# Attention's values beside columns of ones: output and softmax sum from one 128x128 product

## The chip, the cores and the metric

The kernel runs on the eight cores of one Trainium2 chip, one program on all of them, each with tokens of its own. The metric is the device time of the slowest core in microseconds, as the median of several executions. The engines of a core are TensorE (matmuls; PE in the profile, its weight loads PEld), VectorE (DVE), ScalarE (ACT), GpSimd (POOL) and SyncE (SP). TensorE's two clocks are 1.2 and 2.4 GHz.

## What is computed

Four layers over 12,288 tokens of width 1024, 1536 tokens to a core. Layers 0 and 2 are attention, layers 1 and 3 a convolution module; each is followed by a squared-ReLU MLP, and every part has a norm with shift, scale and gate. The change touches attention alone:

```python
def na_context(h, w_qkv, w_o):          # 16 heads of 64
    q, k, v = jnp.split(h @ w_qkv, 3, axis=-1)
    s = jnp.einsum('bqhd,bkhd->bhqk', q, k) * (HEAD_DIM ** -0.5)
    p = jax.nn.softmax(s, axis=-1)
    o = jnp.einsum('bhqk,bkhd->bqhd', p, v)
    return o @ w_o, k, v
# na_latent: the same over a window of 8 rows x 16 columns of the 16x64 grid,
# with a relative position bias, and over 256 cached context keys:
#    p = softmax(concatenate([s_loc + bias, s_ctx]))
#    o = p_loc @ v_loc + p_ctx @ v_ctx
```

## The kernel before

A planner in Python (`make_plan`) writes out by hand, for each engine, the order of all its instructions; every producer raises a semaphore and every consumer waits for a count. So an engine's queue is fixed, and an instruction that waits holds up all that is behind it on its engine.

Activations are kept transposed: features on the 128 partitions, tokens along them. A head pair `hp` (8 of them) fills 128 partitions, head 0 (`par` 0) on partitions 0 to 63 and head 1 on 64 to 127. The core's queries are cut in six blocks of 256. A block of the first four (the sampled grid) is a unit of three or four steps: one step `ctx` over the cached keys and two or three steps `own` over chunks of 128 keys of its rows, with bias. Blocks 4 and 5 (prompts) are units of one step `pair`. So a head pair has 16 steps, an attention 128.

A step has these instructions:

- `scores` (line 978, TensorE): keys times queries, the array as two halves of 64 rows (64*128 in the profile), into two PSUM banks, one per head
- `biased` (line 1289, VectorE), for `own` steps only: adds the bias table, from PSUM to a buffer; this frees the score banks
- `probs` (lines 1137, 1143, 1146, ScalarE): the exponential, to `pT` in bf16; for `ctx` and `pair` steps it reads PSUM itself and frees the banks
- `pv` (lines 1006 and 1009, TensorE): for each key chunk two matmuls of values times probabilities, head 0 into partitions 0 to 63 and head 1 into 64 to 127 of columns 0 to 255 of a bank, then two of ones times probabilities into the same halves of columns 256 to 511. Each has 64 stationary columns (128*64 in the profile)

At a unit's end come `sumln` (line 1154, ScalarE), the logarithm of the sums, `recip` (line 1159, ScalarE), the exponential of minus that, and `att_out` (line 1297, VectorE), which multiplies the output by it, casts to bf16 and writes `oT`; this frees the unit's bank. Units take banks 4 and 5 in turn.

The loop runs over k = 1, 3, 5, ... A turn of it puts on the queues: scores of steps k+1 and k+2; values of k-2 and k-1; on ScalarE one `probs` (the one without bias first), then the `sumln` and `recip` of units that ended, then the other `probs`; on VectorE the bias of k+1 and k+2, then `att_out`; and then some matmuls of a stream (line 945) that fills TensorE: projections of the next head pairs in head pairs 0 to 6 (nine matmuls of 512 columns a turn in 0 to 3, five or six in 4 to 6), output projections late in head pair 7. Their results leave PSUM over VectorE (`q_out`, line 1222; `staged`, line 1274). Keys and values go to four staging buffers, from where SyncE stores them and GpSimd casts them to bf16 (`k_out`, line 1374; `v_out`, line 1380). A staging buffer is taken again when its cast and its store are done.

Weights come in pieces of 1024 KB (as bf16) through a ring of three buffers, loaded by GpSimd's queue (line 1368) as each piece is dropped. GpSimd's queue also has the loads of bias tables, cached keys (`ck`) and cached values (`cv`). In the first attention, pieces of the conditioning weights (`ada`, line 908) are used between the turns.

## Time and profile before

| | |
|---|---|
| median of 3 runs | 2648.57 us (2647.95 to 2648.62) |
| span of the profiled execution, slowest core (core 2) | 2643.4 us |
| spans of the eight cores in it | 2614.9 to 2643.4 us |
| TensorE busy | 89% |
| VectorE, ScalarE, GpSimd busy | 43%, 39%, 8% |

The profiled execution has no device time of its own beside its span; the median of the runs lies 5.2 us above the span. A span counts from the first to the last instruction of a core. Busy times of TensorE are modelled: a matmul's duration contains its latency, and matmuls overlap, so distances from start to start tell more than durations.

### The profile page before, as it was taken

How to read it: one execution, taken by the hardware profiler on the slowest of the kernel's cores; microseconds unless marked ns; L12 is line 12 of the kernel's file. 1: busy time of each engine (PE TensorE's matmuls, PEld its weight loads, DVE VectorE, ACT ScalarE, POOL GpSimd, SP SyncE). 2: the span in 40 equal slices, each digit the busy share in tenths (PEclk: the TensorE clock that was granted, in tenths of full speed). 3: DMA queues.
4: the chain of work that ended last, by engine and by line, in shares of the span. 5: the costliest groups of instructions: out<-in, count | busy, mean ns of one | idle time of the engine just before them, and what ended most of it. 6: DMA issues, size and time to landing. Idle time of an engine off the chain costs nothing.

```text
span 2643.4 us, 42112 instructions; the slowest of 8 cores (2614.9 to 2643.4 us)
## 1 busy us (share of the span) xinstructions
PE 2362.7 (89%) x15723; PEld 1131.1 (43%) x15952; DVE 1136.7 (43%) x1710; ACT 1023.3 (39%) x1529; POOL 224.0 (8%) x311
## 2 busy tenths in 40 slices
PE   2798879999989878999979997899998997899997
PEld 1344434444434433444434544344443453344443
DVE  1466654323235555323235776432333564532323
ACT  2455763103143555203243677430223446620324
POOL 1111100000000031000002110000000003000000
PEclk9899999999999989999999999899999997999998
DMA  8755504555423205655424441255550420222222
GB/s 164 173 119 119 119 15 76 101 101 101 93 40 63 58 1 84 120 98 100 80 38 122 110 101 31 38 101 101 100 93 16 92 60 1 46 51 48 48 48 96
DMA packets 75445, 209.29 MB, mean 79 GB/s; under 512 B 6768, under 2 KB 17136, under 8 KB 75248
## 3 DMA queue, kind: packets, MB, share of 16 engines
q0 software_dynamic: 46544, 165.76, 35.0%
q1 hardware_dynamic: 28704, 40.83, 4.6%
q8 instruction: 132, 2.16, 0.3%
q14 instruction: 65, 0.53, 0.1%
HBM read 329.59 MB, written 31.46 MB: 137 GB/s over the span
## 4 chain that ended last, share of the span: by engine, by line
PE 77%; issue 6%; DVE 6%; ACT 5%; DMA 5%; SPq 0%; DVEq 0%; ACTq 0%; POOL 0%; POOLq 0%
PE ps L896 56%; PE ps L945 10%; DMA ring<-wall 4%; PE ps L1026 3%; PE ps L978 2%; DVE scr L1250 2%; DVE scr L1289 2%; PE ps L919 2%; PE ps L1006 1%; PE ps L908 1%; DMA xTs<-xT 1%; PE ps L1009 1%; ACT hTs L1118 1%; DVE xTs L1259 1%; PE ps L1061 1%
## 5 line engine op out<-in xcount | busy, mean ns | idle before, releaser
L896 PE MATMUL ps<-hTs,ring 128*128 128x512 bf16 x4076 | 922.4, 385 | 50.8 <-DVE scr L1250 21.6
L896 PE MATMUL ps<-big,ring 128*128 128x512 bf16 x3010 | 684.1, 383 | 26.0 <-DVE scr L1250 20.9
L896 PEld LDWEIGHTS ps<-hTs,ring 128*128 128x128 bf16 x4160 | 408.4, 99 | 549.8 <-issue 81.6
L1127 ACT ACTIVATE big<-ps 128x512 f32<-128x512 f32 x384 | 228.3, 596 | 784.1 <-PE ps L896 778.0
L1259 DVE SCALAR_TENSOR_TENSOR xTs<-ps,mod,xTs 128x512 f32<-128x512 f32 x288 | 214.4, 750 | 634.8 <-PE ps L896 570.8
L896 PEld LDWEIGHTS ps<-big,ring 128*128 128x128 bf16 x3072 | 301.6, 99 | 389.3 <-issue 39.0
L1265 DVE TENSOR_TENSOR big<-big 128x512 bf16<-128x512 f32 x384 | 265.2, 692 | 425.4 <-ACT big L1127 425.4
L1082 ACT ACTIVATE scr<-xTs 128x512 bf16<-128x512 f32 x200 | 122.3, 625 | 409.2 <-DVE xTs L1259 358.6
L1368 POOL DMA_DIRECT2D ring<-wall x140 | 100.3, 717 | 1800.6 <-PE ps L896 1224.6
L1289 DVE SCALAR_TENSOR_TENSOR scr<-ps,vecs_s,scr 128x512 f32<-128x512 f32 (+1 forms) x320 | 194.8, 663 | 39.8 <-PE ps L978 39.1
L945 PE MATMUL ps<-hTs,ring 128*128 128x512 bf16 x729 | 181.8, 390 | 24.1 <-DVE scr L1250 7.4
L1137 ACT ACTIVATE scr<-scr 128x1024 bf16<-128x1024 f32 (+1 forms) x160 | 147.0, 919 | 108.6 <-DVE scr L1289 108.6
L1250 DVE TENSOR_TENSOR scr<-xTs,ps 128x512 f32<-128x512 f32 x216 | 139.3, 684 | 44.3 <-ACT ps L1103 41.5
L1118 ACT ACTIVATE hTs<-scr,mod,coef 128x512 bf16<-128x512 f32 x192 | 139.4, 801 | 30.1 <-DVE scr L1250 30.1
L919 PE MATMUL ps<-scr,onesb 128*128 128x512 bf16 x190 | 73.3, 402 | 65.2 <-ACT scr L1082 64.8
L1006 PE MATMUL ps<-scr,big 128*64 128x256 bf16 (+3 forms) x1024 | 117.4, 273 | 2.4 <-ACT scr L1137 0.9
L945 PEld LDWEIGHTS ps<-hTs,ring 128*128 128x128 bf16 x768 | 69.5, 99 | 109.9 <-issue 43.6
L1009 PE MATMUL ps<-scr,onesb 128*64 128x256 bf16 (+3 forms) x1024 | 112.6, 267 | 0.0
L945 PE MATMUL ps<-big,ring 128*128 128x512 bf16 x374 | 96.3, 404 | 15.4 <-ACT scr L1082 13.5
L1026 PE MATMUL ps<-scr 128*32 128x384 bf16 x1632 | 97.5, 333 | 6.9 <-DVE scr L1327 3.5
L945 PE MATMUL ps<-ring,hTs 128*128 128x512 bf16 x362 | 92.1, 398 | 12.5 <-DMA ring<-wall 7.0
L978 PE MATMUL ps<-big 64*128 64x256 bf16 (+3 forms) x1024 | 81.6, 266 | 23.7 <-DVE scr L1289 12.6
(72 smaller groups left out, 1436.4 us busy)
## 6 DMA issues: line engine op xcount, KB each, us to landing
ring<-wall POOLq DMA_DIRECT2D x140, 1024.0 KB, 9.3
kTo<-big SPq DMA_DIRECT2D x48, 256.0 KB, 3.6
vo<-big SPq DMA_DIRECT2D x48, 256.0 KB, 2.7
scr<-tabs POOLq DMA_DIRECT2D x16, 736.0 KB, 7.7
scr<-big SPq DMA_DIRECT2D x128, 54.0 KB, 3.0
yT<-scr SPq DMA_DIRECT2D x24, 256.0 KB, 2.2
xTs<-xT POOLq DMA_DIRECT2D x2, 2048.0 KB, 29.1
xTs<-xT SPq DMA_DIRECT2D x1, 2048.0 KB, 29.8
```

Source lines behind the costliest of these rows:

```text
L896: ins = e.matmul(ps[b], lhsT=wv[:, kc, fc * fw:(fc + 1) * fw], rhs=src[:, kc, t * 512:(t + 1) * 512], start=(kc == 0), stop=(kc == nk - 1))
L945: ins = e.matmul(ps[b], lhsT=lhsT, rhs=rhs, start=(kc == 0), stop=(kc == 7))
L1006: e.matmul(ps[b][64 * par:64 * par + 64, c0:c0 + n], lhsT=src[:, c, h * 64:(h + 1) * 64], rhs=pt[:, par, o:o + n], start=first, stop=True, ...
L1009: ins = e.matmul(ps[b][64 * par:64 * par + 64, 256 + c0:256 + c0 + n], lhsT=ones_b[:, 0:64], rhs=pt[:, par, o:o + n], start=False, stop=Tr ...
L1026: ins = e.matmul(ps[b][32 * q:32 * q + 32, 0:NTAU], lhsT=wt[(4 * ch + q) % NWT][:, o:o + 32], rhs=s4[:, 4 * cl + q, :, d:d + 64], start=(d ...
L1118: e.activation(out=hT[:, c, t * 512:(t + 1) * 512], in_=ntmp[m % 3][:, :], func=AF.Identity, scale=coefs[l % 2][:, k, c, s_:s_ + 1], bias= ...
L1127: e.activation(out=relu_t[u % 3][:, :], in_=ps[b], func=AF.Relu).then_inc(sems["relu"], 1)
L1137: e.activation(out=pT[k % 4][:, :, 0:n], in_=zb[z % 2][:, :, 0:n], func=AF.Exp).then_inc(sems["probs"], 1)
L1250: e.tensor_tensor(out=ntmp[m % 3][:, :], in0=xs(c, t), in1=ps[b], op=ALU.mult).then_inc(sems["norm_mul"], 1)
L1259: e.scalar_tensor_tensor(out=out, in0=in0, scalar=mods[l % 2][:, g0 + fch, s_:s_ + 1], in1=out, op0=ALU.mult, op1=ALU.add).then_inc(sems[" ...
L1265: e.tensor_tensor(out=hid[:, (j % 4) * 4 + fc, t * 512:(t + 1) * 512], in0=relu_t[u % 3][:, :], in1=relu_t[u % 3][:, :], op=ALU.mult).then ...
L1289: e.scalar_tensor_tensor(out=zb[z % 2][:, :, o:o + n], in0=two[:, :, o:o + n], scalar=V("gate", 1, c * 4 + blk), in1=tab[hp % 2][:, :, o0: ...
```

## The change

The cast values `Vb` and the cached values `cvb` get a layout of 192 columns per head pair: 64 of head 0, 64 of ones, 64 of head 1. A stationary operand of 128 columns at offset 0 is then head 0's values and the ones, at offset 64 the ones and head 1's values. One matmul per head and key chunk gives output and sums together, on opposite halves of the partitions; head 0 in columns 0 to 255 of the bank, head 1 in columns 256 to 511. The products of `ones_b` are gone. The logarithm and the final multiplication are done once per head, over 64 partitions; the reciprocal stays one instruction. The ones of `Vb` are filled by GpSimd, twice per attention; those of the cached values come from the host in the input. `Vb` becomes two buffers, for head pairs 0 to 3 and 4 to 7, and shares memory with the part of `oT` that is written later. The space for GpSimd's DMA descriptors is set to 8192 bytes per partition, and the cast of the values becomes two instructions.

```diff
+        for j in range(2):
+            p.add("pool", "head_ones", "head_ones", (i, j), ("products", p.count["products"]) if l else None)
...
-            p.add("act", "recip", "sumln", key, k, st)
+            for par in range(2):
+                p.add("act", "recip", "sumln", key + (par,), k, st)
             p.add("act", "recip", "recip", (i, st["hp"], st["blk"]), st)
...
-            p.freed[st["bank"]] = p.add("dve", "att_out", "att_out", (i, st["hp"], st["blk"]), st)
+            key = (i, st["hp"], st["blk"])
+            for par in range(2):
+                p.freed[st["bank"]] = p.add("dve", "att_out", "att_out", key + (par,), st)
+            at[("att_out",) + key] = p.freed[st["bank"]]
...
-    nc = bass.Bass("TRN2", target_bir_lowering=False)
+    nc = bass.Bass("TRN2", target_bir_lowering=False, dynamic_dma_scratch_size=8192)
...
-    cv_d = nc.dram_tensor("cv", [2, 256, D], F32, kind="ExternalInput").ap()
+    cv_d = nc.dram_tensor("cv", [2, 256, 1536], F32, kind="ExternalInput").ap()
...
-    Vb = cut(big, 0, 12 * 2048, BF16).rearrange("p (b f) -> p b f", b=12)
-    oT = cut(big, 24576, 8 * TOK * 2, BF16).rearrange("p (c t) -> p c t", c=8)
+    oT = cut(big, 0, 8 * TOK * 2, BF16).rearrange("p (c t) -> p c t", c=8)
+    Vb = [cut(big, 12288 + 18432 * n, 18432, BF16).rearrange("p (b f) -> p b f", b=12) for n in range(2)]
...
-                    src = cvb if st["kind"] == "ctx" else Vb
+                    v, o1 = (cvb, hp * 192) if st["kind"] == "ctx" else (Vb[hp // 4], hp % 4 * 192)
                     for par in range(2):
-                        h = 2 * hp + par
-                        e.matmul(ps[b][64 * par:64 * par + 64, c0:c0 + n], lhsT=src[:, c, h * 64:(h + 1) * 64],
-                                 rhs=pt[:, par, o:o + n], start=first, stop=True, skip_group_check=True)
-                    for par in range(2):
-                        ins = e.matmul(ps[b][64 * par:64 * par + 64, 256 + c0:256 + c0 + n],
-                                       lhsT=ones_b[:, 0:64], rhs=pt[:, par, o:o + n], start=False, stop=True,
+                        o0 = 256 * par + c0
+                        ins = e.matmul(ps[b][:, o0:o0 + n], lhsT=v[:, c, o1 + 64 * par:o1 + 64 * par + 128],
+                                       rhs=pt[:, par, o:o + n], start=first and par == 0, stop=True,
                                        skip_group_check=True)
...
-                e.activation(out=rcp[st["bank"] % 2][:, :], in_=ps[st["bank"]][:, 256:512],
+                o, s0 = 64 * par, 64 - 64 * par
+                e.activation(out=rcp[st["bank"] % 2][o:o + 64, :],
+                             in_=ps[st["bank"]][s0:s0 + 64, 256 * par:256 * par + 256],
                              func=AF.Ln).then_inc(sems["recip"], 1)
...
-                e.tensor_tensor(out=oT[:, hp, blk * 256:(blk + 1) * 256], in0=ps[st["bank"]][:, 0:256],
-                                in1=rcp[st["bank"] % 2][:, :], op=ALU.mult).then_inc(sems["att_out"], 1)
+                e.tensor_tensor(out=oT[o:o + 64, hp, blk * 256:(blk + 1) * 256],
+                                in0=ps[st["bank"]][o:o + 64, 256 * par:256 * par + 256],
+                                in1=rcp[st["bank"] % 2][o:o + 64, :], op=ALU.mult).then_inc(sems["att_out"], 1)
...
-                e.tensor_copy(out=Vb[:, blk, j * 512:(j + 1) * 512], in_=stg[s % 4][:, :]).then_inc(
-                    sems["kv_cast"], 1)
+                v = Vb[j][:, blk, :].rearrange("p (n f) -> p n f", f=64)
+                for par in range(2):
+                    ins = e.tensor_copy(out=v[:, 2 * par::3, :],
+                                        in_=stg[s % 4][:, :].rearrange("p (n e f) -> p n e f", e=2, f=64)[:, :, par, :])
+                ins.then_inc(sems["kv_cast"], 1)
...
+            elif kind == "head_ones":
+                if job[2]:
+                    w.wait_ge(*job[2])
+                v = Vb[key[1]].rearrange("p b (n f) -> p (b n) f", f=64)
+                e.memset(v[:, 1::3, :], 1.0).then_inc(sems["head_ones"], 1)
```

## Rows read from the trace of the kernel before

**Rows 1.** The page of the slowest core: span, engine shares, chain that ended last.

```profile
span 2643.4 us, 42112 instructions; the slowest of 8 cores (2614.9 to 2643.4 us)
...
PE 2362.7 (89%) x15723; PEld 1131.1 (43%) x15952; DVE 1136.7 (43%) x1710; ACT 1023.3 (39%) x1529; POOL 224.0 (8%) x311
...
PE 77%; issue 6%; DVE 6%; ACT 5%; DMA 5%; SPq 0%; DVEq 0%; ACTq 0%; POOL 0%; POOLq 0%
```

**Rows 2.** Groups by line: count, busy us and mean ns, idle before by releaser.

```profile
L1006 PE MATMUL ps<-scr,big 128*64 128x256 bf16 (+3 forms) x1024 | 117.4, 273 | 2.4 <-ACT scr L1137 0.9 <-DVE big L1297 0.6
L1009 PE MATMUL ps<-scr,onesb 128*64 128x256 bf16 (+3 forms) x1024 | 112.6, 267 | 0.0
...
L908 PEld LDWEIGHTS ps<-scond,ring 128*128 128x128 bf16 x1536 | 45.5, 97 | 29.3 <-issue 19.7
L1297 DVE TENSOR_TENSOR big<-ps,scr 128x256 bf16<-128x256 f32 x96 | 40.8, 425 | 61.7 <-ACT scr L1159 61.4
```

**Rows 3.** Windows of the second attention: stretch, us, busy by engine (x), PEclk, DMA.

```profile
1420.90:1448.90 28.00, 27.30 (x260) 14.82 (x264) 20.02 (x35) 18.16 (x29) 5.05 (x8) 1.00 0.32 86
1529.80:1554.90 25.10, 22.75 (x237) 12.34 (x240) 18.44 (x33) 18.25 (x28) 3.23 (x5) 1.00 0.50 104
1601.90:1617.90 16.00, 11.89 (x108) 6.51 (x109) 8.46 (x16) 12.92 (x21) 0.72 (x1) 0.79 0.38 68
```

The busy columns are TensorE, its weight loads, VectorE, ScalarE and GpSimd.

**Rows 4.** TensorE's timeline, second attention: start us, us, line, count.

```profile
1446.34 0.28 PE L1006 MATMUL ps<-scr,big 128*64 128x256 bf16 x2
1446.45 0.28 PE L1009 MATMUL ps<-scr,onesb 128*64 128x256 bf16 x2
...
1450.25 0.28 PE L1009 MATMUL ps<-scr,onesb 128*64 128x256 bf16 x2
1450.46 2.12 PE L945 MATMUL ps<-hTs,ring 128*128 128x512 bf16 x9
1452.51 0.50 PE L978 MATMUL ps<-big 64*128 64x128 bf16 x6
```

**Rows 5.** ScalarE's timeline over the same two turns.

```profile
1446.61 1.11 ACT L1143 ACTIVATE scr<-ps,vecs_s 128x1024 bf16<-128x1024 f32 x1 [0.74 <-PE ps L1009]
1447.62 0.38 ACT L1154 ACTIVATE scr<-ps 128x256 f32<-128x256 f32 x1
1448.09 0.42 ACT L1159 ACTIVATE scr<-scr 128x256 f32<-128x256 f32 x1
```

**Rows 6.** VectorE's timeline over the same two turns.

```profile
1445.02 0.43 DVE L1297 TENSOR_TENSOR big<-ps,scr 128x256 bf16<-128x256 f32 x1 [0.36 <-ACT scr L1159]
1445.36 0.68 DVE L1222 TENSOR_SCALAR big<-ps 128x512 bf16<-128x512 f32 x1
...
1448.60 0.43 DVE L1297 TENSOR_TENSOR big<-ps,scr 128x256 bf16<-128x256 f32 x1 [0.65 <-ACT scr L1159]
1449.02 0.69 DVE L1274 COPY big<-ps 128x512 f32<-128x512 f32 x1
1449.62 2.84 DVE L1289 SCALAR_TENSOR_TENSOR scr<-ps,vecs_s,scr 128x512 f32<-128x512 f32 x5
```

**Rows 7.** TensorE's timeline in the first attention.

```profile
232.91 0.97 PE L908 MATMUL ps<-scond,ring 128*128 128x2 bf16 x32 [4.37 <-DMA ring<-wall]
```

**Rows 8.** Timelines of ScalarE and VectorE in head pair 7, second attention.

```profile
1612.28 0.37 ACT L1154 ACTIVATE scr<-ps 128x256 f32<-128x256 f32 x1
...
1610.54 0.42 DVE L1297 TENSOR_TENSOR big<-ps,scr 128x256 bf16<-128x256 f32 x1 [0.64 <-ACT scr L1159]
1610.88 1.40 DVE L1289 SCALAR_TENSOR_TENSOR scr<-ps,vecs_s,scr 128x512 f32<-128x512 f32 x2
```

**Rows 9.** GpSimd's fills by line, its first cast, and VectorE's fifth staging copy.

```profile
L1416 POOL MEMSET big<- 128x192 bf16 x8 | 1.8, 284 | 0.0
...
1385.53 0.60 POOL L1374 CAST big<-big 128x512 bf16<-128x512 f32 x1 [7.56 <-DVE big L1274]
...
1393.33 0.69 DVE L1274 COPY big<-ps 128x512 f32<-128x512 f32 x1 [1.03 <-PE ps L945]
```

More of the change, by code:

```diff
@@ L820, in build_program @@
     ring = [nc.alloc_sbuf_tensor(f"ring{i}", [128, 4096], BF16) for i in range(3)]
-    big = nc.alloc_sbuf_tensor("big", [128, 77824], U8)
+    big = nc.alloc_sbuf_tensor("big", [128, 79872], U8)
     scr = nc.alloc_sbuf_tensor("scr", [128, 30208], U8)
@@ L851, in build_program @@
     ckT = cut(big, 69632, 4096, BF16).rearrange("p (c k) -> p c k", c=8)
-    cvb = cut(big, 73728, 4096, BF16).rearrange("p (c f) -> p c f", c=2)
+    cvb = cut(big, 73728, 6144, BF16).rearrange("p (c f) -> p c f", c=2)
     pT = [cut(scr, int(2048 * n), 2048, BF16).rearrange("p (h q) -> p h q", h=2) for n in (0, 1, 2, 13.75)]
@@ L985, in tensor_program @@
                 w.wait_ge(*at["probs", i, kk])
+                w.wait_ge(*at["head_ones", i, 1])
                 if freed:
@@ L1147, in scalar_program @@
             elif kind == "sumln":
-                i, hp, blk = key
+                i, hp, blk, par = key
                 k, st = job[2:]
@@ L1151, in scalar_program @@
                 w.wait_ge(*at["normed", 2 * i, 0, 7, 2])
-                if ("recip_before",) + key in slot:
-                    w.wait_ge(*at[slot[("recip_before",) + key]])
-                e.activation(out=rcp[st["bank"] % 2][:, :], in_=ps[st["bank"]][:, 256:512],
+                if ("recip_before", i, hp, blk) in slot:
+                    w.wait_ge(*at[slot["recip_before", i, hp, blk]])
+                o, s0 = 64 * par, 64 - 64 * par
+                e.activation(out=rcp[st["bank"] % 2][o:o + 64, :],
+                             in_=ps[st["bank"]][s0:s0 + 64, 256 * par:256 * par + 256],
                              func=AF.Ln).then_inc(sems["recip"], 1)
@@ L1157, in scalar_program @@
                 st = job[2]
-                w.wait_ge(*at[("sumln",) + key])
+                w.wait_ge(*at[("sumln",) + key + (1,)])
                 e.activation(out=rcp[st["bank"] % 2][:, :], in_=rcp[st["bank"] % 2][:, :], func=AF.Exp,
@@ L1293, in vector_program @@
             elif kind == "att_out":
-                i, hp, blk = key
+                i, hp, blk, par = key
                 st = job[2]
+                o = 64 * par
                 w.wait_ge(*at["recip", i, hp, blk])
-                e.tensor_tensor(out=oT[:, hp, blk * 256:(blk + 1) * 256], in0=ps[st["bank"]][:, 0:256],
-                                in1=rcp[st["bank"] % 2][:, :], op=ALU.mult).then_inc(sems["att_out"], 1)
+                e.tensor_tensor(out=oT[o:o + 64, hp, blk * 256:(blk + 1) * 256],
+                                in0=ps[st["bank"]][o:o + 64, 256 * par:256 * par + 256],
+                                in1=rcp[st["bank"] % 2][o:o + 64, :], op=ALU.mult).then_inc(sems["att_out"], 1)
             elif kind == "glu":
@@ L1505, with beside_ones @@
     zeros_ck = np.zeros((2, D, 256), np.float32)
-    zeros_cv = np.zeros((2, 256, D), np.float32)
+    def beside_ones(cv):
+        t = np.ones((2, 256, 8, 3, 64), np.float32)
+        t[:, :, :, 0::2] = cv.reshape(2, 256, 8, 2, 64)
+        return t.reshape(2, 256, 1536)
+    zeros_cv = beside_ones(np.zeros((2, 256, D), np.float32))
     tabs, no_tabs = build_tabs(inp["rpb"].reshape(2, 8, 2, 15, 31)), build_tabs(None)
@@ L1520 @@
             m["ckT"] = np.ascontiguousarray(ck.transpose(0, 2, 1)).astype(np.float32)
-            m["cv"] = np.ascontiguousarray(inp["cache_v"][sb].reshape(2, 256, D)).astype(np.float32)
+            m["cv"] = beside_ones(np.asarray(inp["cache_v"][sb], np.float32))
         else:
```

## The prediction, made before the changed kernel ran

> **What bounds the kernel now.** I read the page's engine shares and its chain first: TensorE is busy 89% of the span and holds 77% of the chain that ended last, VectorE and ScalarE hold 6% and 5% [rows 1]. Then the groups by line, for the products of attention's values: 1024 matmuls against the values (line 1006) and 1024 against the ones (line 1009), and per block of 256 queries one logarithm (line 1154), one reciprocal (line 1159) and one multiplication (line 1297, 96 in all) [rows 2]. The means there (about 270 ns) are latencies, not the time that one takes from TensorE. So then the timeline, for the distance from start to start, and the windows, for who bounds which part.
>
> The windows split attention in three parts [rows 3]. For head pairs 0 to 3 (28.0 us for 16 steps) TensorE is busy 27.3 us: it is full. For head pairs 4 to 6 (25.1 us) fewer projection products fill in, TensorE is busy 22.8 us, and it waits at several places. At the start of head pair 7 (16 us) there are no projections left, and ScalarE is busiest (12.9 us, TensorE 11.9 at a mean clock of 0.79).
>
> **What the change takes from TensorE.** The four matmuls of one key chunk become two. The timeline shows them in pairs: two of line 1006 at 1446.34, the next pair 0.11 us later, and so on [rows 4]. The two of a pair have one row because they start together, on the two column halves of the array. Two pairs take 0.22 us; afterwards two matmuls over all 128 columns take 256 columns each one after the other, which by the same 0.11 us is 0.22 us again. The columns that stream through the array are the same in number. The halved number of matmuls is worth nothing by this.
>
> What does go is a change of the array's shape. From the last pair (1450.25) to the next projection (1450.46) there are 0.21 us in place of 0.11: 0.10 us for going from 128*64 to 128*128 [rows 4]. Afterwards both are 128*128. The scores stay 64*128, so the switches into and out of them stay. Of the 64 turns of the loop per attention (a turn is two steps), some 61 have projections behind the values: 122 x 0.10 = 12.2 us over both attentions, if nothing else holds TensorE.
>
> The Trainium skill (TensorEngine Tiling (Array Packing), Instruction Overhead) says that a matmul costs some 60 cycles however few columns it has; 25 ns at 2.4 GHz for each of 1024 matmuls fewer is an estimate of 26 us gained. I don't take it, since the trace has the two of a pair on one start, and 32 matmuls of 2 columns in 0.97 us (line 908) [rows 2, 7].
>
> **Weights.** The stationary operand becomes 128 columns wide, one load for each 0.11 us. The nearest row is line 908, where each matmul has a load of 128x128 and 32 of them end in 0.97 us, 0.03 us each [rows 7]. So loads fit under 0.11 us: cost 0. If they did not overlap at all, 1024 x 0.10 us (line 908's loads have a mean of 97 ns [rows 2]) would be +100 us; that is the far bound.
>
> The Trainium skill (TensorE: Matmul & The Clock Gate, The mechanism) has weight loads overlap running matmuls only where the row groups differ. Here they don't, which would give the +100 us; line 908 speaks against it.
>
> **What ScalarE and VectorE get.** A head's sums now stand on the other half of the partitions than its output, and in other columns, so the logarithm and the final multiplication are made twice, each over 64 partitions and 256 elements. I take it that half the partitions save nothing. Back to back, starts lie closer than a duration: what follows VectorE's multiplication of 1445.02 starts at 1445.36, 0.34 us later [rows 6]. That is 0.09 less than a duration. For ScalarE I take the same overlap, so 0.37 [rows 8] - 0.10 = 0.27 us. Per block +0.27 us on ScalarE and +0.34 us on VectorE; bounds 0.27 to 0.38 and 0.34 to 0.43, if nothing overlaps. For 96 blocks that is +26 and +33 us of work. The windows leave room for it on average (VectorE 20.0 of 28.0 us, six blocks add 2.0 [rows 3]); the question is whose turn it is.
>
> **Where it meets the path.** Follow the first two turns of a head pair, at 1445.3 and 1448.9 [rows 4 to 6]. TensorE's values end a unit there. ScalarE waits for the last products of line 1009 (to 1446.61), then takes the exponential of the context scores, the logarithm (1447.62), the reciprocal (1448.09). VectorE waits for that (idle 0.65 us), multiplies at 1448.60, copies at 1449.02, and only then adds the bias of the next two steps from 1449.62 to 1452.46. That frees the score banks for TensorE's turn at 1452.51: it comes within 0.1 us of TensorE's own work. So VectorE's queue behind line 1297 is a second path of the same length. The change lengthens it by 0.27 + 0.34 = 0.61 us, while TensorE's side gets 0.2 us shorter. The time between these values and the scores two turns later then grows by 0.61 us, and the savings of these two turns are lost.
>
> The other blocks' multiplications stand in VectorE's order behind the bias of their own turn, and the turn after them has one biased step or none (VectorE has 8 us free in 28 [rows 3]): 0.
>
> - Head pairs 0 to 3: +0.61, less 0.10 for five turns in which no wait follows: +0.1 each, +0.4.
> - Head pairs 4 to 6: the same +0.61, but only three turns without a wait behind them (TensorE idles 2.3 us per 16 steps [rows 3]): +0.3 each, +0.9.
> - Head pair 7, first half: the chain runs over ScalarE and VectorE alone. Five logarithms lie on it (the last at 1612.28), and one multiplication right ahead of a bias (1610.54 and 1610.88) [rows 8]: 5 x 0.27 + 0.34 = +1.7. Its later turns and the last values save 0.10 seven times: +1.0.
> - The second attention: +0.4 + 0.9 + 1.0 = +2.3.
> - The first: in two of its head pairs a weight piece arrives late just behind this place (4.37 us of waiting at 232.91 [rows 7]) and takes in the 0.61: +2.3 - 1.2 = +1.1.
>
> Sum +3.4 us.
>
> **Edits that I cost at nothing.** The two fills with ones (3072 elements each): GpSimd's fill of 192 elements took 284 ns, one by 1.5 ns an element at most, so under 4.6 us each; GpSimd idles 7.56 us just before the second attention's first cast (1385.53), and the fifth staging copy, the first that waits for a cast, comes at 1393.33 [rows 9]. Uncovered: up to 9 us in each attention. The casts of the values become two: GpSimd is busy 8% [rows 1]. The larger cached values (a half more bytes, once per attention) sit behind the token loads in GpSimd's queue, and what comes behind them is needed only much later: 0. Uncovered it is a quarter of the bytes of one weight piece (512 KB grow by 256; a piece has 1024), whose lateness above was 4.37 us: 1 us. The smaller descriptor space: 0, unless a queue fills up.
>
> **The sum.** The span of 2643.4 us [rows 1] + 3.4 = 2646.8; the median of the runs shown (2648.57) is 5.2 above this span, so 2652.0 us.
>
> **Rivals.**
> - Faster: VectorE's queue is not the second path, because the bias was ready earlier than it looks, and TensorE keeps its 12 us; 2648.6 - 12.2 = 2636.4, or some part of it, 2640. For it: TensorE is full in head pairs 0 to 3. Against: the bias ends at 1452.46 and scores start at 1452.51. It decides when the slack there is over 0.6 us. 0.17.
> - Slower: at the end of each head pair two units end in one turn, so the lengthening there is 2 x 0.27 + 0.34 = 0.9 us. By the rows, the second one's multiplication (1445.02, done 1445.45) would then end at 1446.3, and the values that need its bank start at 1446.34: a tie. With durations at their upper bounds it is late by 0.3 to 0.6 us in each of 14 head pairs, and the bias behind it as well: +4 to +8, 2656 to 2660. It decides from 0.9 us of lengthening. 0.30.
> - The matmul count pays after all: 1024 x 0.025 = -26, 2627. 0.03.
> - Weight loads do not hide: up to 2750. 0.03.
> - The forecast, 2648 to 2656 by the bounds of its terms: 0.47.
>
> A measurement of this kernel tells some 0.2% (5.3 us) from no change. Faster (below 2643.3): 0.18. Same: 0.47. Slower (above 2653.9): 0.35, being the slower rival, the weight loads and a little of the forecast. The range 2638 to 2661 leaves out the far ends.
>
> **What the new profile would show.** Lines 1006 and 1009 become one line of 1024 matmuls 128*128, 0.11 us apart; from the last to the next projection 0.11 in place of 0.21. In head pairs 0 to 3, 16 steps take 28.1 us, not 27.2, with a wait of some 0.4 us of the scores (line 978) for the bias (line 1289) once per head pair. Head pairs 4 to 6: 25.4 us. Logarithms 0.27 apart, multiplications 0.34 apart. Wrong would be: 27.2 us for 16 steps (the faster rival), or TensorE's values waiting for the multiplication at each head pair's start (the slower one).

## The result, and the profile after

The changed kernel takes 2713.95 us (median of 4 runs) against 2648.26 us for the kernel before on the same chip: ratio 1.0238, 95% interval 1.0221 to 1.0255. 2652.0 was forecast, with 2661 as the upper end of the range. One of the four executions was a slow one (2819.77 us, the cores of one die at a lower clock), so every ratio, every difference and every other median in this document is of fast executions alone: 2713.20 us for the changed kernel, 64.9 us more than before. Most of it lies in the two attentions: in the mean of the eight cores, from the first to the last exponential of each, +33.8 us in the first and +25.5 us in the second, where +1.1 and +2.3 had been forecast. The other 12.9 us of the 72.2 by which the profiled spans differ in the mean lie outside, 7.1 of them between the attentions.

The page of the changed kernel's slowest core, the same rows as [rows 1]:

```profile
span 2713.2 us, 40316 instructions; the slowest of 8 cores (2690.8 to 2713.2 us)
...
PE 2381.7 (88%) x14705; PEld 1127.4 (42%) x14928; DVE 1183.2 (44%) x1806; ACT 1070.8 (39%) x1625; POOL 240.6 (9%) x363
...
PE 72%; DVE 9%; ACT 6%; issue 6%; DMA 6%; SPq 0%; POOL 0%; DVEq 0%; ACTq 0%; POOLq 0%
```

TensorE's share of the chain fell from 77% to 72% of a longer span, and VectorE's rose from 6% to 9%. The groups by line (they answer to [rows 2]):

```profile
L951 PE MATMUL ps<-hTs,ring 128*128 128x512 bf16 x730 | 186.9, 391 | 36.3 <-DVE big L1280 12.5 <-ACT hTs L1122 10.7 <-DVE scr L1256 7.4
...
L1013 PE MATMUL ps<-scr,big 128*128 128x256 bf16 (+3 forms) x1024 | 136.2, 275 | 10.6 <-DVE big L1304 10.1 <-ACT scr L1141 0.3
...
L1304 DVE TENSOR_TENSOR big<-ps,scr 64x256 bf16<-64x256 f32 x192 | 81.0, 422 | 95.3 <-ACT scr L1165 92.3
...
L1159 ACT ACTIVATE scr<-ps 64x256 f32<-64x256 f32 x192 | 72.5, 378 | 7.0 <-PE ps L1013 2.4
```

The 2048 matmuls are 1024. The products (line 1013) wait 10.1 us for the multiplications (line 1304), where line 1006 waited 0.6 [rows 2]. The projections (line 951) wait 12.5 us for the staging copies (line 1280), a wait that the prediction doesn't have at all. The windows of the same eight, eight and four turns as in [rows 3], same columns:

```profile
1463.98:1494.60 30.62, 27.83 (x197) 14.27 (x200) 22.33 (x40) 20.93 (x35) 4.85 (x11) 1.00 0.27 75
1583.93:1612.25 28.32, 23.07 (x174) 11.92 (x176) 21.45 (x39) 21.51 (x34) 3.22 (x5) 1.00 0.44 93
1664.70:1683.47 18.77, 14.15 (x76) 6.55 (x77) 10.17 (x20) 15.07 (x27) 0.72 (x1) 0.64 0.33 57
```

So 28.00 us became 30.62, 25.10 became 28.32 and 16.00 became 18.77. The granted clock is 1.00 in the first two, as before; TensorE's clock has no part there.

In the first attention it has a part. The windows over nearly all of it, core 2, before and changed, with the same columns:

```profile
120.00:350.00 230.00, 201.12 (x2101) 110.89 (x2129) 149.10 (x265) 147.34 (x221) 32.70 (x51) 0.98 0.52 114
119.00:384.00 265.00, 213.84 (x1627) 111.97 (x1652) 171.75 (x312) 171.51 (x268) 32.83 (x61) 0.93 0.51 97
```

In the mean of the eight cores TensorE spends 8 us of the first attention at 1.2 GHz before and 32 us in the changed kernel. Most of these stretches lie right behind pauses ahead of four of the six `ada` products (line 908, now 914), which grew from 6.7 to 12.3 us in the mean. If TensorE had worked all through them, half of the 24 us more, 12 of the 33.8 us, would be lost to the clock; this is an upper estimate.

One head pair on TensorE's timeline (start, duration, line, tile, count, wait before):

```profile
1474.70 0.39 PE L984 MATMUL ps<-big 64*128 64x256 bf16 x4 [0.19 <-DVE scr L1295]
...
1475.91 1.03 PE L951 MATMUL ps<-ring,hTs 128*128 128x512 bf16 x4
1477.42 1.24 PE L951 MATMUL ps<-ring,hTs 128*128 128x512 bf16 x5 [0.48 <-DVE big L1280]
...
1483.25 0.59 PE L951 MATMUL ps<-ring,hTs 128*128 128x512 bf16 x2
1484.89 1.67 PE L951 MATMUL ps<-hTs,ring 128*128 128x512 bf16 x7 [1.04 <-DVE big L1280]
...
1490.64 0.60 PE L1013 MATMUL ps<-scr,big 128*128 128x256 bf16 x4
1491.85 0.60 PE L1013 MATMUL ps<-scr,big 128*128 128x256 bf16 x4 [0.61 <-DVE big L1304]
...
1499.00 0.39 PE L984 MATMUL ps<-big 64*128 64x256 bf16 x4 [0.54 <-DVE scr L1295]
```

Five waits of three kinds in 24 us: the projections wait twice for a copy that frees their bank (0.48 and 1.04 us), the values once for a multiplication that frees theirs (0.61), the scores for the bias (0.19 and 0.54). VectorE and ScalarE ahead of the two longest of them:

```profile
1481.75 0.78 ACT L1159 ACTIVATE scr<-ps 64x256 f32<-64x256 f32 x2
1482.62 0.42 ACT L1165 ACTIVATE scr<-scr 128x256 f32<-128x256 f32 x1
```

```profile
1483.14 0.87 DVE L1304 TENSOR_TENSOR big<-ps,scr 64x256 bf16<-64x256 f32 x2 [1.25 <-ACT scr L1165]
1484.05 1.29 DVE L1280 COPY big<-ps 128x512 f32<-128x512 f32 x2
...
1489.51 0.88 DVE L1304 TENSOR_TENSOR big<-ps,scr 64x256 bf16<-64x256 f32 x2 [0.75 <-ACT scr L1165]
1490.83 0.88 DVE L1304 TENSOR_TENSOR big<-ps,scr 64x256 bf16<-64x256 f32 x2 [0.44 <-ACT scr L1165]
```

VectorE stands idle for 1.25 us until ScalarE has made two logarithms and a reciprocal; then two multiplications; only then the copy that was ready long before, and TensorE's next projection starts at 1484.89, 0.14 us after the first copy's end. The chain of waits runs through the same instructions:

```profile
1481.75 0.38 ACT scr L1159
1482.16 0.38 ACT scr L1159
1482.62 0.43 ACT scr L1165
...
1483.59 0.32 DVE big L1304
1484.05 0.70 DVE big L1280
...
1484.89 1.67 PE ps L951 x7
```

**Price of the split.** Starts on the timelines of the slowest core, median distance to the next instruction, in ns (the first row is of the 48 blocks whose logarithm follows the exponential of a biased step):

| from, to | before | changed | wide_twice | split_only | extra_halves |
|---|---|---|---|---|---|
| probabilities to first logarithm | 963 | 1080 | 963 | 962 (34 times), 1080 (14) | 963 |
| logarithm to logarithm | - | 404 | 263 | 389 | 263, 263 |
| last logarithm to reciprocal | 456 | 466 | 466 | 470 | 458 |
| multiplication to multiplication | - | 446 | 341 | 447 | 331, 331 |
| last multiplication to copy or bias | 340 | 459 | 331 | 459 | 331 |

In the changed kernel a block costs ScalarE 117 + 404 + 10 = 0.53 us more, and VectorE 446 + 459 - 340 = 0.56 us more. I had 0.27 and 0.34, with 0.38 and 0.43 as upper bounds.

### The profile page after: what moved, and what is told of

Same layout as the page of the kernel before. It is cut to its first block, busy times and chain, and to the rows that moved or that the text cites. A ratio compares the mean times of both kernels' runs of the same rounds, so it can differ in the third digit from the quotient of the medians.

```text
span 2713.2 us, 40316 instructions; the slowest of 8 cores (2690.8 to 2713.2 us)
## 1 busy us (share of the span) xinstructions
PE 2381.7 (88%) x14705; PEld 1127.4 (42%) x14928; DVE 1183.2 (44%) x1806; ACT 1070.8 (39%) x1625; POOL 240.6 (9%) x363
## 4 chain that ended last, share of the span: by engine, by line
PE 72%; DVE 9%; ACT 6%; issue 6%; DMA 6%; SPq 0%; POOL 0%; DVEq 0%; ACTq 0%; POOLq 0%
PE ps L902 54%; PE ps L951 7%; DMA ring<-wall 5%; PE ps L1030 3%; DVE scr L1295 3%; PE ps L1013 2%; DVE scr L1256 2%; PE ps L984 2%; ACT scr L1159 1%; PE ps L914 1%; PE ps L925 1%; DVE big L1280 1%; DVE xTs L1265 1%; ACT hTs L1122 1%; DVE big L1304 1%
## 5 line engine op out<-in xcount | busy, mean ns | idle before, releaser
L902 PE MATMUL ps<-big,ring 128*128 128x512 bf16 x3010 | 686.6, 384 | 28.9 <-DVE scr L1256 20.9
L951 PE MATMUL ps<-hTs,ring 128*128 128x512 bf16 x730 | 186.9, 391 | 36.3 <-DVE big L1280 12.5
L1013 PE MATMUL ps<-scr,big 128*128 128x256 bf16 (+3 forms) x1024 | 136.2, 275 | 10.6 <-DVE big L1304 10.1
L1304 DVE TENSOR_TENSOR big<-ps,scr 64x256 bf16<-64x256 f32 x192 | 81.0, 422 | 95.3 <-ACT scr L1165 92.3
L1013 PEld LDWEIGHTS ps<-scr,big 128*128 128x128 bf16 x1024 | 86.1, 101 | 53.1 <-issue 39.2
```

Source lines behind the costliest of these rows:

```text
L902: ins = e.matmul(ps[b], lhsT=wv[:, kc, fc * fw:(fc + 1) * fw], rhs=src[:, kc, t * 512:(t + 1) * 512], start=(kc == 0), stop=(kc == nk - 1))
L951: ins = e.matmul(ps[b], lhsT=lhsT, rhs=rhs, start=(kc == 0), stop=(kc == 7))
L1013: ins = e.matmul(ps[b][:, o0:o0 + n], lhsT=v[:, c, o1 + 64 * par:o1 + 64 * par + 128], rhs=pt[:, par, o:o + n], start=first and par == 0, ...
```

## The experiments

Median us, and ratio to the kernel before on the same chip with its 95% interval; then how much longer each attention is than before (mean of eight cores, us), and the time of a steady head pair with nine projection matmuls in each turn, in the second attention (before: 28.03; changed: 31.3). The last two columns are of one execution each. The steady head pair is the same on all cores within some 0.1 us, but the first attention is not: before_8k, the kernel before in all that matters there, reads +5.6, and two of its cores have a lower granted clock in it than the others. A few us in that column tell nothing.

| kernel | us | ratio | attention 1, 2 | head pair |
|---|---|---|---|---|
| changed | 2713.20 | 1.0238 [1.0221, 1.0255] | +33.8, +25.5 | 31.3 |
| wide_once | 2644.46 | 0.9996 [0.9983, 1.001] | +1.6, -3.2 | 27.5 |
| wide_twice | 2673.33 | 1.0103 [1.0074, 1.0133] | +15.5, +8.2 | 28.9 |
| split_only | 2701.58 | 1.0210 [1.0186, 1.0234] | +31.2, +23.1 | 30.9 |
| log_split | 2675.65 | 1.0117 [1.0095, 1.0139] | +18.3, +11.5 | 29.0 |
| mult_split | 2662.78 | 1.0063 [1.0047, 1.008] | +14.0, +6.7 | 29.2 |
| extra_halves | 2707.39 | 1.0239 [1.0213, 1.0264] | +34.6, +27.1 | 31.5 |
| copies_first | 2677.48 | 1.012 [1.0097, 1.0144] | +10.6, +19.4 | 30.6 |
| after_late | 2672.38 | 1.0093 [1.0076, 1.011] | +9.0, +16.5 | 30.1 |
| after_order | 2684.68 | 1.0157 [1.013, 1.0184] | +22.3, +14.2 | 29.1 |
| before_late | 2644.81 | 0.9993 [0.9983, 1.0004] | -1.2, +4.7 | 29.0 |
| before_order | 2649.05 | 1.0019 [0.9999, 1.0039] | +1.5, -0.6 | 28.0 |
| wide_once_order | 2645.88 | 0.9998 [0.9983, 1.0014] | +1.4, -4.3 | 27.4 |
| logs_swapped | 2707.45 | 1.0233 [1.0212, 1.0253] | +32.1, +26.0 | 31.3 |
| copies_swapped | 2680.60 | 1.0131 [1.0105, 1.0157] | +12.3, +20.3 | 30.7 |
| before_8k | 2645.61 | 1.0008 [0.9978, 1.0037] | +5.6, +0.3 | 28.0 |

**wide_once: the changed products without the split.**

```diff
-lhsT=v[:, c, o1 + 64 * par:o1 + 64 * par + 128],
+lhsT=ones_b[:, :] if par else v[:, c, o1:o1 + 128],
```

and the logarithm and the multiplication of before, over 128 partitions.

> The changed kernel with its matmul form, casts, fills, input and descriptor space, but one logarithm and one multiplication per block over all 128 partitions, as before. To keep the numbers finite, head 1's stationary operand is all ones, so head 1's output is left out. If the loss comes from the split of logarithm and multiplication (theory A), what is left is TensorE's gain of 0.10 us per turn: 2636 us, 12 below before. If it comes from GpSimd's work (the split casts, the fills, the larger cached values; theory B) or from the 128-column matmuls (theory C), the time stays near 2710 us.

Measured 0.9996, where 2636 us had been expected for the case that the split is to blame. Fills, double casts, the longer cached values, the smaller descriptor space and the 128-column products together cost nothing that can be told in the whole kernel, and gain nothing either. TensorE's side, each of these matmuls with a weight load of its own:

```profile
1483.62 0.27 PE L1009 MATMUL ps<-scr,onesb 128*128 128x256 bf16 x1
1483.73 2.11 PE L947 MATMUL ps<-hTs,ring 128*128 128x512 bf16 x9
1485.77 0.23 PE L980 MATMUL ps<-big 64*128 64x128 bf16 x2
1486.35 0.40 PE L980 MATMUL ps<-big 64*128 64x256 bf16 x4 [0.35 <-DVE scr L1289]
```

From the last product to the projection there are 0.11 us, as forecast. In this turn the scores then wait 0.35 us for the bias, and what TensorE saved is waited away. In most others it is kept: a steady head pair takes 27.5 us in place of 28.0, and the second attention is 3.2 us shorter. The first is not: its second and fourth head pair, where the `ada` products wait for weight pieces, take 37.2 and 36.6 us (median of the cores), 33.9 and 34.4 before.

**wide_twice: the same, with logarithm and multiplication issued twice over 128 partitions,** the first of each into a spare buffer. This is the split at exactly the price that I had forecast.

```diff
+dst = rcp[st["bank"] % 2] if par else spare_f[:, :]
+e.activation(out=dst[:, :], in_=ps[st["bank"]][:, 256:512], func=AF.Ln)
```

> As wide_once, but logarithm and multiplication are issued twice per block, each over all 128 partitions (the first result of each goes to a spare buffer). This is what the prediction priced: 0.27 us more per block on ScalarE and 0.34 us on VectorE. If its paths were right and only the price of a 64-partition instruction was off: 2650 to 2656 us. If a second instruction of any width is what costs (paths missed): 2680 to 2710 us.

```profile
1445.48 0.38 ACT L1161 ACTIVATE sparef<-ps 128x256 f32<-128x256 f32 x1
1445.74 0.39 ACT L1161 ACTIVATE scr<-ps 128x256 f32<-128x256 f32 x1
```

```profile
1446.74 0.42 DVE L1305 TENSOR_TENSOR spareb<-ps,scr 128x256 bf16<-128x256 f32 x1 [0.50 <-ACT scr L1166]
1447.08 0.41 DVE L1305 TENSOR_TENSOR big<-ps,scr 128x256 bf16<-128x256 f32 x1
```

0.26 and 0.34 us apart: my prices. The time is 2673.33, 28.9 us over wide_once, between the two ranges that I had expected (2650 to 2656 with my paths, 2680 to 2710 with paths missed). With the prices right, the placing was wrong by about that much; the rest comes from the price.

**split_only: the kernel before with both instructions halved** (partitions 0 to 63, then 64 to 127) and nothing else. In these two lines b stands for the unit's bank.

```diff
-e.activation(out=rcp[b % 2][:, :], in_=ps[b][:, 256:512], func=AF.Ln)
+e.activation(out=rcp[b % 2][o:o + 64, :], in_=ps[b][o:o + 64, 256:512], func=AF.Ln)   # o = 0, 64
```

> The kernel before, with its matmuls, casts and buffers, but logarithm and multiplication split into two of 64 partitions each. Theory A: all of the loss and none of TensorE's gain, 2714 + 12 = about 2726 us. Theories B and C: no change, 2648 us.

Measured 1.021, 57.8 us over the kernel before where the changed kernel is 64.9 over it, with TensorE's four matmuls per chunk as they were. That is less than the 2726 expected, which added to the changed kernel's time a gain of 12 us that wide_once does not show; why it is also 7 us less than the changed kernel no run tells.

**log_split and mult_split: one of the two halved.**

> The kernel before with only the logarithm split into two of 64 partitions. The split of both cost +57 us. On one serial chain (logarithm, reciprocal, multiplication, copies, bias) the costs should add by their lengths: about 0.5 of 1.1 us per block, +20 to +30 us, 2665 to 2675. If ScalarE's part hides (it idles more than VectorE): under +8 us.

> The kernel before with only the multiplication split into two of 64 partitions: 0.56 us more per block on VectorE. If lengths on one chain add: +25 to +35 us, 2670 to 2680. If VectorE's queue (copies and bias behind the multiplication) is the whole path: +50 us, and log_split near nothing.

The logarithm's split makes a block 389 + 14 ns longer on ScalarE, and once per block another 117 ns are lost, ahead of the next logarithm or of the exponential of a `ctx` or `pair` step, whichever comes first (last section): 0.52 us, 50 us over 96 blocks. It costs 29.7 us (2675.65 against 2645.94 of before on the same chip). The multiplication's makes it 0.57 us longer on VectorE, 54 us, and costs 16.8, less than both of its theories had. Each us of ScalarE costs 0.59 us, each of VectorE 0.31. The order of the queues gives a reason, which no run tests by itself: the logarithm delays its own multiplication, and with it all that is queued behind that; the multiplication delays only what is queued behind.

**copies_first: the changed kernel with the multiplications moved behind the projections' copies of their turn.**

```diff
-            for n in ended:
-                finish(n)
             if stream:
...
+            for n in ended:
+                finish(n)
```

> The changed kernel with one move in the order of each turn: the copies that empty the projections' banks stand ahead of the multiplications in VectorE's queue, not behind them. If the lengthening reaches TensorE over these copies (waits of 1.04 us before line 951), most of those waits go: 2680 to 2700 us. If it reaches TensorE over the bias or the unit's bank alone: 2710 us or more.

33.7 us over the kernel before are left of 64.9. In the second attention it takes away only 6 (25.5 to 19.4). In the first it takes away something else as well: TensorE's waits ahead of the four `ada` products (line 914) go from 12.3 to 2.3 us in the mean of the cores (6.7 before), and the time at 1.2 GHz from 32 to 15 us. Part of these waits is for a weight piece, part for VectorE's copies, which also stood behind the multiplications. The waits of TensorE in the first attention of the changed kernel, core 2:

```profile
PE ps L984 <- DVE scr L1295: 10.4, 18, 0.9
PE ps L914 <- DMA ring<-wall: 10.3, 2, 5.2
PE ps L951 <- DVE big L1280: 9.5, 13, 1.1
...
PE ps L914 <- DVE big L1228: 5.1, 2, 2.5
PE ps L1013 <- DVE big L1304: 4.3, 7, 0.7
```

And of copies_first:

```profile
PE ps L984 <- DVE scr L1295: 9.6, 14, 1.1
PE ps L1013 <- DVE big L1304: 8.9, 14, 1.4
PE ps L984 <- ACT scr L1150: 8.0, 11, 3.0
...
PE ps L951 <- DVE big L1280: 2.2, 2, 1.1
```

On this core no wait of line 914 for a weight piece is left. The copies' wait goes from 9.5 to 2.2 us; the values' wait for the multiplication doubles (4.3 to 8.9).

**before_late, after_late: the multiplications behind the next turn's bias too.**

> The kernel before with another order on VectorE: a multiplication stands behind the bias of the next turn, or at the last turn of a head pair behind the copies (head pair 7: behind the copies of its own turn). If VectorE's queue behind the multiplication is a second path as long as TensorE's, then taking the multiplication out of it gives a little: 2636 to 2643 us. If not: 2644 to 2650.

> The changed kernel with the same order on VectorE. The copies alone brought it from +65 to +33 us. With the bias ahead of the multiplication too, what is left is ScalarE's longer queue and the bank of the unit: 2645 to 2665 us. If it stays above 2670, ScalarE's 0.53 us per block are on the path themselves.

The kernel before doesn't gain by it: one turn in eight becomes 4.53 us, in which the values wait for their bank (hence 29.0 us per head pair), and the first attention makes it up: there the waits ahead of the `ada` products go from 6.7 to 3.1 us in the mean of the cores. The changed kernel is better by it than by copies_first, at 26.4 us over the kernel before, with the same turn at 5.31 us. That is above the 2645 to 2665 expected; with one turn in eight waiting for the values' bank, it does not show that ScalarE's longer queue alone is to blame, as the expectation would have it.

**before_order, after_order, wide_once_order: the same, except in the last turn of a head pair and in head pair 7,** where the multiplication stays early because the next values need its bank.

```diff
+            if s == 15 or hp == 7:
+                for n in ended:
+                    finish(n)
...
+            if not (s == 15 or hp == 7):
+                pending.extend(ended)
```

> The kernel before with the same order of VectorE's queue as the last kernel. Theory: its multiplications are short enough to cost nothing where they stand, so nothing is gained: ratio 0.998 to 1.001. Rival (the order itself is better whatever the multiplications cost): 0.995 or less.

> The changed kernel, with VectorE's order alone changed: the multiplications of a block stand behind the projections' copies of their turn and behind the bias of the next turn, except in the last turn of a head pair and in head pair 7, where they stay where they are. Theory (the longer logarithms and multiplications cost time by the paths they stand on: the projection banks' copies, the bias, and at the end of a head pair the values' bank): the two copies-behind-multiplication waits go and the bank is no later than in the changed kernel, so a head pair takes about 29.1 us (before 28.0, changed 31.3, both orders tried so far 30.1): ratio to the kernel before about 1.006 to 1.009, better than the 1.009 and 1.012 of the two orders before. Rival (ScalarE's 0.5 us per block delays the probabilities whatever VectorE's order is): it stays at 1.009 or above.

> The changed kernel's products, with one logarithm and one multiplication over 128 partitions per block (the stationary operand of a pair's second head is all ones, so that head's output is left out), and this same order of VectorE's queue. Theory: TensorE's 0.10 us per turn (12 us in all) did not show when this kernel was run in the old order, because the bias and the copies behind the multiplication set the turn; with them out of the way a head pair takes about 27.1 us and the ratio is 0.994 to 0.997. Rival: the 0.10 us per turn is covered by something else than VectorE's order (ScalarE's probabilities), and it stays at 0.999 to 1.001.

The head pair of after_order is 29.1 us, as expected, and still the kernel takes 1.0157, not 1.006 to 1.009: I had only counted head pairs 0 to 3. The later ones and the first attention, where the waits ahead of the `ada` products are back (11.8 us in the mean of the cores, against 2.3 in copies_first and 2.6 in after_late), cost more. None of the three orders brings the changed kernel back to the kernel before. For wide_once the new order makes a steady head pair 27.4 us, where the old one has 27.5 and before_order 28.0: 0.64 of the 0.96 us that eight turns can save, most of it there already in the old order. In the whole second attention that is 4.3 us, in the first none, and after the first attention 2 to 5 us are lost again at one weight piece (below). So the ratio stays at 0.9998, and my expectation of 0.994 to 0.997 fell.

**extra_halves: the kernel before, and two more logarithms and multiplications over partitions 0 to 63 ahead of the whole ones.** It also has the changed kernel's smaller descriptor space, which changes nothing that can be told (before_8k).

```diff
+e.activation(out=spare_f[b % 2][0:64, :], in_=sums[0:64, :], func=AF.Ln)
+e.activation(out=spare_f[2 + b % 2][0:64, :], in_=sums[0:64, :], func=AF.Ln)
 e.activation(out=rcp[b % 2][:, :], in_=sums, func=AF.Ln)
```

> The kernel before, complete, and per block two more logarithms and two more multiplications over the same partitions 0 to 63 into spare buffers, ahead of the whole ones. It measures the distance from start to start. Theory: what costs 0.12 us is a change of the number of partitions (128 to 64 or 64 to 128) or of the half, and two instructions over the same half stand as near to each other as two over all partitions: 0.26 us on ScalarE, 0.34 us on VectorE between the two extra ones, 0.38 and 0.45 from the second of them to the whole one. Rival: an instruction over 64 partitions has a longer tail whatever follows: 0.38 and 0.45 between the two extra ones too. The time of the kernel would be about 1.04 by both (1.2 to 1.5 us more per block on the two engines).

```profile
1507.18 0.36 ACT L1162 ACTIVATE sparef<-ps 64x256 f32<-64x256 f32 x1
1507.44 0.37 ACT L1163 ACTIVATE sparef<-ps 64x256 f32<-64x256 f32 x1
1507.71 0.37 ACT L1165 ACTIVATE scr<-ps 128x256 f32<-128x256 f32 x1
```

Neither 64 partitions nor the step from 64 to 128 costs anything: 0.26 us both times, and 0.33 on VectorE. Both theories expected 0.38 and 0.45 from the second extra instruction to the whole one; both missed that. What is left as the cause of the 0.12 us is the start in the upper half: the changed kernel and split_only have instructions that start at partition 64, this one has none. Its total, 1.0239 where 1.04 was expected, comes from 0.53 and 0.65 us more per block: nearly the same lengthening as in the changed kernel, and nearly the same loss.

**logs_swapped, copies_swapped: the changed kernel's two logarithms in the other order,** first the one that reads the lower half and writes the upper.

> The changed kernel, complete, with the two logarithms of each block in the other order: first the one that reads partitions 0 to 63 and writes 64 to 127, then the one that reads 64 to 127. Theory: ScalarE starts an instruction 0.12 us later if it reads from the other start partition than the one ahead of it; so from the probabilities to the first logarithm it is 0.96 us again in place of 1.08, the second stays 0.40 behind, and a block costs ScalarE 0.12 us less. 96 blocks with about half of that on the path: 5 to 8 us less than the changed kernel, ratio to the kernel before 1.021 to 1.022. Rival: the start partition of the output sets it; then 1.08 stays and the ratio stays at 1.024.

> The changed kernel with the projections' copies ahead of the multiplications in VectorE's queue (which gave 1.012) and the two logarithms of a block in the other order as in the last kernel. Theory: 0.12 us less per block on ScalarE, which sets the values' bank at the end of each head pair here (a turn of 5.31 us): ratio 1.009 to 1.011. Rival (output partition, or ScalarE not on the path): 1.012.

It stays at 1080 ns from the probabilities to the first logarithm, and at 400 to the second. So it isn't the input's half alone: reading the upper half and writing the lower costs the 0.12 us, and so does the reverse. Lower to lower is free only where ScalarE's last read of PSUM was of the lower half too (split_only: 962 in 34 blocks, 1080 in the other 14). The ratios don't move beyond their intervals.

**before_8k: the kernel before with the smaller descriptor space.**

> The kernel before with the changed kernel's smaller descriptor space alone (8192 in place of the default). Theory: it does nothing: ratio 0.999 to 1.001, and the stretch between 1048 and 1085 us, which was 3 to 5 us longer in the kernels built on the changed one and 0 to 1 us in those built on the kernel before, is as before. Rival: the smaller space delays a weight piece: 1.001 to 1.003, with that stretch 3 us longer.

No effect that can be told: 1.0008 [0.9978, 1.0037], and the stretch from 1048 to 1085 us is 0.9 us longer in the mean of the cores. That stretch is 3.2 us longer in the changed kernel, 2.8 in wide_once and 4.9 in wide_once_order, at one wait for a weight piece (1.1 us before, 4.0 in wide_once). Its cause stays open; it isn't the descriptor space.

## Why the prediction was wrong, step by step

- **Matmul count, weight loads: right.** The products stand 0.11 us apart, each with its own load, and wide_once as a whole is at 0.9996. The Trainium skill's rule on weight loads (TensorE: Matmul & The Clock Gate, The mechanism) would have given +100 us; the 0.11 us speak against it here, as line 908 did. The estimate of 26 us from its 60 cycles per matmul (TensorEngine Tiling (Array Packing), Instruction Overhead) did not show either. Line 908 was no evidence against those 60 cycles, as I had used it: 32 matmuls of 2 columns in 0.97 us are 0.03 us each, about that much. What the runs show is that nothing of the kind is added to a matmul of 256 columns.
- **Shape switch, 0.10 us per turn: right in size, not in worth.** The turns without a wait went from 3.59 to 3.47 and from 3.27 to 3.15 us. Of the 6.1 us for each attention wide_once keeps 3.2 in the second and none in the first, and nothing that can be told in the kernel. I had bias and scores within 0.1 us of each other [rows 4, 6] and used it only for the first two turns of a head pair. wide_once keeps its 0.12 us in five of a head pair's eight turns; in the other three a TensorE that is early waits instead.
- **Price of the halves: wrong size.** 0.53 and 0.56 us per block in place of 0.27 and 0.34. The upper bounds (a whole duration, nothing overlapping) were no bounds: the 446 and 459 ns from start to start on VectorE are more than the 422 of a duration, and I bounded one distance per engine where two of each block lose the overlap. The overlap that I read from whole instructions doesn't hold where the partition half changes.
- **Where it meets the path: the step that failed.** I let one place per head pair count and wrote "the other blocks' multiplications stand in VectorE's order behind the bias of their own turn: 0". wide_twice has my prices and loses 28.9 us against wide_once, where by this step no more than the +3.4 and the 12.2 of savings, 15.6 us, could have gone. The missing path: the projections use two banks in turn, and the copy that frees one of them stands in VectorE's queue behind the multiplication. I had the copy at 1449.02 behind the multiplication [rows 6] and followed only the bias behind it, not the projections that wait for the copy. In two blocks of a head pair the multiplication ahead of such a copy itself waits for the whole of ScalarE's logarithm and reciprocal (1.25 us idle at 1483.14), so both engines' lengthening reaches TensorE: as a wait of 1.04 us for 1.09 us of lengthening in one, of 0.48 in the other. "VectorE has 8 us free in 28" was an average: it is free while it waits for the reciprocal at the head of its own queue.
- **The first attention's waits for weight pieces: wrong.** I let two of them take in 0.61 us each. TensorE's pauses ahead of the four `ada` products grew instead, from 6.7 to 12.3 us in the mean of the cores. Late pieces do not explain it: the waits put down to them are 4.4 us before and 4.1 in the changed kernel in that mean (7.3 and 10.3 on core 2). The `ada` products need a bank that one of VectorE's copies frees (2.5 us each at two places on every core, 0.8 before), the same missing path again, and the time at 1.2 GHz behind the pauses had no place in my sum.
- **Head pair 7:** forecast +1.7 us for its first half, measured +2.77 (16.00 to 18.77). The chain was right; at 0.53 and 0.56 in place of 0.27 and 0.34, 5 x 0.53 + 0.56 = 3.2. The granted clock fell there too, from 0.79 to 0.64.
- **The slower rival: right place, too small.** The values wait 0.61 us for the multiplication where two units end in one turn (1491.85). But it is one of five waits, and the whole is +3.3 us per head pair, not +0.3 to +0.6.
- **Fills, casts, cached values, descriptor space at 0:** wide_once and before_8k agree, but for some 3 us at one weight piece in wide_once, whose cause is open.

Of the 64.9 us, the step from wide_once to wide_twice shows 28.9 at the forecast prices, and the rest, 36 us, comes with the 0.26 and 0.22 us per block that the price was off. Where both engines get longer in the old order, half or more of it comes out at the end: wide_twice 0.60 us more per block and 0.50 us lost for each of them (28.9 of 58), split_only 1.09 and 0.55, extra_halves 1.18 and 0.54, the changed kernel 1.09 and 0.62. On one engine alone it was 0.59 for ScalarE (log_split) and 0.31 for VectorE (mult_split).

## What to carry to other kernels

Before an instruction is costed at nothing, walk down the whole queue behind it and ask of each entry who waits for it: here a copy that freed a matmul bank stood behind the multiplication, and an engine at 43% was on the path because it stood idle at the head of its own queue. Moving work from a full TensorE pays only if the engines that share its turn have slack at the same moments; here about half of TensorE's saving in the second attention was kept, and half or more of what was added on ScalarE and VectorE came out as time. Halving an instruction by partitions saves nothing, and each change of the start partition between neighbours costs 0.12 us more.

## What the hardware showed that I had not expected

ScalarE and VectorE start an instruction over 64 partitions as soon after the one ahead as one over 128 (263 and 331 ns), as long as all start at partition 0. Where the start partition changes between 0 and 64, they lose about 0.12 us: 1080 in place of 963 ns ahead of a logarithm that crosses the halves either way, 389 to 404 in place of 263 between two logarithms, 446 in place of 331 to 341 between two multiplications, and 459 in place of 331 to 341 behind the second. The later instruction then starts 0.02 to 0.04 us after the end of the one ahead (a logarithm of the changed kernel takes 380 ns, the exponential ahead of it 1057), where otherwise it starts about 0.09 us before that end.

On ScalarE it need not be the neighbour. In split_only the first logarithm reads and writes the lower half, and still it comes in two kinds:

```profile
1488.29 1.06 ACT L1141 ACTIVATE scr<-scr 128x1024 bf16<-128x1024 f32 x1 [1.89 <-DVE scr L1294]
1489.37 0.78 ACT L1159 ACTIVATE scr<-ps 64x256 f32<-64x256 f32 x2
1490.24 0.42 ACT L1164 ACTIVATE scr<-scr 128x256 f32<-128x256 f32 x1
1490.57 1.04 ACT L1141 ACTIVATE scr<-scr 128x1024 bf16<-128x1024 f32 x1
1491.63 1.11 ACT L1147 ACTIVATE scr<-ps,vecs_s 128x1024 bf16<-128x1024 f32 x1
...
1495.32 1.06 ACT L1141 ACTIVATE scr<-scr 128x1024 bf16<-128x1024 f32 x1 [1.94 <-DVE scr L1294]
1496.29 0.76 ACT L1159 ACTIVATE scr<-ps 64x256 f32<-64x256 f32 x2
```

The logarithm of 1489.37 comes 1.08 us behind the exponential, that of 1496.29 0.97. What lies between them and tells them apart is line 1147, which reads PSUM; the exponentials of line 1141 and the reciprocal read SBUF (`scr`). Over all eight cores of split_only, the distance from a biased step's exponential to the first logarithm is 1080 in all 112 blocks where ScalarE has read nothing from PSUM since the logarithm of the upper half, and 960 to 970 in all 272 where it has. In these the context exponential has paid in the logarithm's place: 1060 to 1080 ns behind the exponential of line 1141, where the kernel before has 950. From a reciprocal to the next block's first logarithm it is 440 in split_only and 322 in before and extra_halves for the same reason. So what counts for the input is the start partition of ScalarE's last read of PSUM. For the output, logs_swapped shows it: behind a context exponential, which reads and writes from partition 0, a logarithm that reads the lower half and writes the upper comes after 1140 ns, where before has 1010. What the engine does in that time no run shows.
